# A hybrid encoder layer on eight cores: two sets of split weights, and W_out in the weight stream, for the cores with one to four blocks

### Which function is being tuned?

```python
D_MODEL, SEQ, CHUNK, PEER_HEADS, PEER_TOPK = 1024, 1024, 64, 8, 16
n1 = rmsnorm(x, norm_mix_w)
proj = einsum('bsd,de->bse', n1, w_in)      # 7 sections of 512 columns: q, f, i, g, dq, dk, dv
hg_out = hgrn2_group(q, f, i, g, lower_bounds, hgrn_norm_w)       # gated recurrence, 4 heads
da_out = diff_attention_group(dq, dk, dv, diff_lambda, diff_norm_w)  # chunk-causal, 4 heads
h = x + einsum('bse,ed->bsd', concat([hg_out, da_out]), w_out)
n2 = rmsnorm(h, norm_ffn_w)
# PEER: per token and head two lists of 128 sub-keys, 16 of 16384 experts
qh = n2 @ w_query ; s1, s2 = qh halves @ sub_keys
idx, top_s = top 16 of (top16(s1) + top16(s2))
y = h + sum over heads, k: softmax(top_s) * gelu(u[idx] . n2) * v[idx]
return rmsnorm(y, norm_final_w)
```

### Which lines change?

The change adds a flag, few, to the plan of a core; it is true on cores 1, 3, 5 and 7 (one to four blocks). Their versions hold the high and low parts of the weights in two sets that take turns by section, and raw chunks in twelve places. The second set lies in the halves of XH and XL that these cores do not fill. W_out becomes sections 7 and 8 of the same stream: it is loaded, rounded and subtracted chunk by chunk. The heads are taken between the sections G and DV as well as DK, all DV products come before the attention scores, and the buffers of DV, of the query weights and of the gather's ring lie elsewhere. The versions of five to eight blocks keep the order they had. GpSimd's program now also branches by core. The diff is cut to its core.

```diff
+WO_, RAW = 7, 12
...
+        self.few = tiles <= 4
...
+    def w_set(self, section):
+        return section % 2 if self.few else 0
     def w_free(self, c):
-        before, k = c // KD - 1, c % KD
+        before, k = c // KD - 1 - self.few, c % KD
+        if before < 0:
+            return None
         return k == KD - 1, (sum(s in ORDER[:before + 1] for s, _ in self.groups) if k == KD - 1
                              else before * (KD - 1) + k + 1)
...
+        W_HI, W_LO = [WH, at("WH2", 32, [P, KD, 512], F32R)], [WL, at("WL2", 64, [P, KD, 512], F32R)]
+        W_RAW = [WRAW[:, k, :] for k in range(KD)] + [at(f"WRAW{i}", 130 + 4 * i, [P, 512])[:, :] for i in range(RAW - KD)]
...
-        INP, DV = at("INP", 144, [P, TT, 512]), at("DV", 144, [P, TT, 512])
+        INP = at("INP", 144, [P, TT, 512])
+        DV = {few: at("DV" + "few" * few, kb, [P, 4 if few else TT, 512]) for few, kb in ((False, 144), (True, 152))}
...
-        WQ = [at(f"WQ{i}", kb, [P, KD, 512]) for i, kb in enumerate((96, 172, 32, 64))]
+        WQ = {few: [at(f"WQ{i}{'few' * few}", kb, [P, KD, 512]) for i, kb in enumerate(places)]
+              for few, places in ((False, (96, 172, 32, 64)), (True, (16, 48, 172, 96)))}
...
-        UV = [at(f"UV{i}", kb, [P, 2 * D]) for i, kb in enumerate((16, 24, 48, 56, 80, 88, 112, 120))]
+        UV = {few: [at(f"UV{i}{'few' * few}", kb, [P, 2 * D]) for i, kb in enumerate(places)]
+              for few, places in ((False, (16, 24, 48, 56, 80, 88, 112, 120)), (True, (32, 40, 64, 72, 80, 88, 112, 120)))}
...
                     sp.dma_start(dst, src).then_inc(consts_in, 16)
                 for dst, src in ((masks[:, :, :], level_masks), (kmask[:, :], key_mask)):
                     sp.dma_start(dst, src).then_inc(masks_in, 16)
-                for c in range(KD, 7 * KD):
-                    wait_all(sp, low_parts(c - KD))
-                    load_w(c)
+                if p.few:
+                    for c in range(KD, 9 * KD):
+                        if c >= RAW:
+                            wait_all(sp, low_parts(c - RAW))
+                        s, k = c // KD, c % KD
+                        src = w_in[:, ORDER[s], k, :] if s < WO_ else w_out[:, s - WO_, k, :]
+                        sp.dma_start(W_RAW[c % RAW], src).then_inc(w_raw_in[c % RAW], 16)
+                else:
+                    for c in range(KD, 7 * KD):
+                        wait_all(sp, low_parts(c - KD))
+                        load_w(c)
...
-                sp.wait_ge(proj_done, p.group[DV_, min(3, p.tiles - 1)] + 1)
-                for i in range(2):
-                    sp.dma_start(WO[i][:, :, :], w_out[:, i, :, :]).then_inc(wo_in[i], 16)
+                if not p.few:
+                    sp.wait_ge(proj_done, p.group[DV_, 3] + 1)
+                    for i in range(2):
+                        sp.dma_start(WO[i][:, :, :], w_out[:, i, :, :]).then_inc(wo_in[i], 16)
                 sp.wait_ge(proj_done, len(p.groups))
                 for i in (0, 1, 2, 3):
-                    if i == 1:
+                    if i == (2 if p.few else 1):
                         sp.wait_ge(at_tr, HEADS)
-                    sp.dma_start(WQ[i][:, :, :], w_q[:, i, :, :]).then_inc(wq_in[i], 16)
+                    elif i == 3 and p.few:
+                        sp.wait_ge(wo_done, 2)
+                    sp.dma_start(WQ[p.few][i][:, :, :], w_q[:, i, :, :]).then_inc(wq_in[i], 16)
...
+                def heads_few():
+                    turn_own(1, 7)
+                    project(DK_, 0)
+                    project(DK_, 1)
+                    hg_score(0)
+                    project(DK_, 2)
+                    pe.wait_ge(q_own, 2)
+                    hg_score(1)
+                    project(DK_, 3)
+                    hg_output(0)
+                    project(G_, 0)
+                    hg_output(1)
+                    hg_score(2)
+                    project(DV_, 0)
+                    hg_score(3)
+                    for g in range(1, min(3, p.tiles)):
+                        project(DV_, g)
+                    hg_output(2)
+                    if p.tiles > 3:
+                        project(DV_, 3)
+                    hg_output(3)
...
+                if p.few:
+                    heads_few()
+                else:
+                    heads_many()
...
                 for g in range(4):
-                    if g < p.tiles:
+                    if not p.few:
                         project(DV_, g)
                     att_scores(g)
...
                     for i in range(2):
-                        pe.wait_ge(wo_hi, 2 * part + i + 1)
-                        pe.wait_ge(wo_lo[part], i + 1)
-                        for j in range(4):
-                            k = 4 * part + j
-                            pe.matmul(bank(i), MTH[:, k, :], WOH[part][:, j, half(i)], start=k == 0, stop=False)
-                            pe.matmul(bank(i), MTH[:, k, :], WOL[i][:, k, :], start=False, stop=False)
+                        if p.few:
+                            wait_all(pe, low_parts((WO_ + i) * KD + ks[-1]))
+                            hi, lo = W_HI[p.w_set(WO_ + i)], W_LO[p.w_set(WO_ + i)]
+                            w_out_hi = {k: hi[:, k, :] for k in ks}
+                        else:
+                            pe.wait_ge(wo_hi, 2 * part + i + 1)
+                            pe.wait_ge(wo_lo[part], i + 1)
+                            lo = WOL[i]
+                            w_out_hi = {k: WOH[part][:, k - 4 * part, half(i)] for k in ks}
+                        for k in ks:
+                            pe.matmul(bank(i), MTH[:, k, :], w_out_hi[k], start=k == 0, stop=False)
+                            pe.matmul(bank(i), MTH[:, k, :], lo[:, k, :], start=False, stop=False)
                         pe.wait_ge(mt_lo, part + 1)
-                        for j in range(4):
-                            k = 4 * part + j
-                            mm = pe.matmul(bank(i), MTL[:, k, :], WOH[part][:, j, half(i)], start=False, stop=k == KD - 1)
+                        for k in ks:
+                            mm = pe.matmul(bank(i), MTL[:, k, :], w_out_hi[k], start=False, stop=k == KD - 1)
                         if part == 1:
...
                 def split(c):
-                    act.wait_ge(w_raw_in[c % KD], 16 * (c // KD + 1))
-                    if c >= KD:
+                    raw = c % (RAW if p.few else KD)
+                    act.wait_ge(w_raw_in[raw], 16 * (c // (RAW if p.few else KD) + 1))
+                    if p.w_free(c):
                         all_groups, count = p.w_free(c)
                         act.wait_ge(proj_done if all_groups else w_used, count)
-                    act.copy(WH[:, c % KD, :], WRAW[:, c % KD, :]).then_inc(w_hi, 1)
+                    act.copy(W_HI[p.w_set(c // KD)][:, c % KD, :], W_RAW[raw]).then_inc(w_hi, 1)
...
+                def heads_few():
+                    split_section(DQ_)
+                    decay(0)
+                    split_section(DK_)
+                    decay(1)
+                    take(DQ_, 0)
+                    take_own(1, DQ, 7, 1.0)
+                    state()
+                    split_section(G_)
+                    decay(2)
+                    split_section(DV_)
+                    decay(3)
+                    take(G_, 0)
+                    take(DV_, 0)
+                    for k in range(KD):
+                        split(WO_ * KD + k)
+                    for g in range(1, p.tiles):
+                        take(DV_, g)
+                    head_norms()
...
                 for g in range(4):
-                    if g < p.tiles:
+                    if not p.few:
                         take(DV_, g)
                     probabilities(g)
+                    if p.few:
+                        for k in (2 * g, 2 * g + 1):
+                            split((WO_ + 1) * KD + k)
                 for g in range(4):
                     if 4 + g < p.tiles:
                         take(DV_, 4 + g)
                     take_turned(g)
-                    if g == 1:
+                    if g == 1 and not p.few:
                         split_out(0)
-                split_out(1)
+                if not p.few:
+                    split_out(1)
                 act.wait_ge(mt_tr, 1)
...
+                def split(c):
+                    i, k = p.w_set(c // KD), c % KD
+                    dve.wait_ge(w_hi, c + 1)
+                    dve.tensor_tensor(W_LO[i][:, k, :], W_RAW[c % (RAW if p.few else KD)], W_HI[i][:, k, :].bitcast(F32), ALU.subtract
+                                      ).then_inc(w_lo["dve"], 1)
...
+                def heads_few():
+                    differences(0)
+                    split_section(DQ_)
+                    differences(1)
+                    split_section(DK_)
+                    dve.wait_ge(masks_in, 32)
+                    dve.wait_ge(q_own, 1)
+                    decayed_queries(0)
```

(154 more changed lines are left out.)

121 lines of the change are left out of this document (33 added, 88 removed).

### What did one profiled run look like?

How to read it: one execution, slowest core, us unless ns; L and a number is a source line. 1 busy time by engine, 2 the same in 40 slices (tenths; PEclk the granted TensorE clock), 3 DMA queues, 4 the chain that set the end, 5 groups by cost and what they waited for, 6 DMA issues and landing times.

```text
span 674.3 us, 6373 instructions; the slowest of 8 cores (585.0 to 674.3 us)
## 1 busy us (share of the span) xinstructions
PE 544.7 (81%) x2060; PEld 339.9 (50%) x2060; DVE 380.1 (56%) x789; ACT 260.4 (39%) x610; POOL 196.0 (29%) x167
## 2 busy tenths in 40 slices
PE   8998999999999999649669479489389396498880
PEld 6886778988766897525235135135134142143230
DVE  3946953587455423883664663653754744854550
ACT  5936126500464452142342333333342333443341
POOL 4204002511220050414424224243243243155320
PEclk9989999999999999969979979979989889799996
DMA  8924302500160749799999999999999999999981
GB/s 228 280 79 127 124 0 76 175 1 0 49 202 6 245 165 327 235 311 329 343 339 344 341 333 338 339 343 344 330 338 344 341 341 371 424 382 424 423 358 45
DMA packets 32311, 170.93 MB, mean 254 GB/s; under 512 B 3968, under 2 KB 4480, under 8 KB 15360
## 3 DMA queue, kind: packets, MB, share of 16 engines
q0 software_dynamic: 18720, 134.23, 55.5%
q1 hardware_dynamic: 13536, 36.07, 17.1%
HBM read 169.76 MB, written 0.52 MB: 253 GB/s over the span
## 4 chain that ended last, share of the span: by engine, by line
PE 43%; DMA 32%; DVE 16%; issue 4%; ACT 3%; SPq 1%; POOL 0%; DVEq 0%; ACTq 0%
DMA UV<-uv,IDX 29%; PE PS L649 14%; PE PS L373 12%; PE PS L370 9%; DMA WRAW<-w_in 2%; DVE WL L919 2%; DVE XL L880 1%; DVE SSQ L893 1%; DVE JUNK L1185 1%; PE PS L550 1%; PE PS L584 1%; PE PS L503 1%; PE PS L489 1%; DVE PROD L955 1%; ACT DIAG L851 1%
## 5 line engine op out<-in xcount | busy, mean ns | idle before, releaser
L649 PE MATMUL PS<-UV,DIAG 128*128 128x512 f32 x512 | 252.3, 637 | 98.2 <-ACT DIAG L851 97.4
L1185 DVE SCALAR_TENSOR_TENSOR JUNK<-UV,N 128x1024 f32<-128x1024 f32 x128 | 154.9, 1225 | 153.7 <-DMA UV<-uv,IDX 152.0
L649 PEld LDWEIGHTS PS<-UV,DIAG 128*128 128x128 f32 x512 | 97.3, 201 | 250.0 <-ACT DIAG L851 156.8
L1246 POOL DMA_INDIRECT UV<-uv,IDX x126 | 133.2, 1057 | 258.8 <-PE PS L649 222.5
L845 ACT ACTIVATE GELU<-DOT 128x1 f32<-128x1 f32 x128 | 25.9, 202 | 168.9 <-DVE JUNK L1185 168.9
L1212 POOL TENSOR_TENSOR WL<-WRAW,WH 128x512 fp32r<-128x512 f32 x26 | 38.4, 1485 | 121.9 <-ACT WH L675 121.5
L373 PE MATMUL PS<-WH,XH 128*128 128x512 f32 x152 | 61.2, 402 | 5.7 <-ACTq L689 1.7
L373 PE MATMUL PS<-WL,XH 128*128 128x512 f32 x152 | 59.4, 391 | 0.0
L373 PE MATMUL PS<-WH,XL 128*128 128x512 f32 x152 | 59.3, 390 | 0.0
L851 ACT ACTIVATE DIAG<-consts,COEF 128x128 f32<-128x128 f32 x128 | 51.4, 401 | 5.1 <-PE PS L649 1.0
L919 DVE TENSOR_TENSOR WL<-WRAW,WH 128x512 fp32r<-128x512 f32 x30 | 34.1, 1185 | 30.1 <-ACT WH L675 30.0
(11 more groups left out here) (211 smaller groups left out, 578.5 us busy)
## 6 DMA issues: line engine op xcount, KB each, us to landing
WRAW<-w_in SPq DMA_DIRECT2D x56, 256.0 KB, 4.9
WQ<-w_q SPq DMA_DIRECT2D x4, 2048.0 KB, 16.8
XRAW<-x_t SPq DMA_DIRECT2D x16, 256.0 KB, 7.3
WO<-w_out SPq DMA_DIRECT2D x2, 2048.0 KB, 12.3
UV<-uv,IDX POOLq DMA_INDIRECT x126, 16.3
SUB<-sub_t SPq DMA_DIRECT2D x2, 512.0 KB, 10.7
masks<-level_masks SPq DMA_DIRECT2D x1, 512.0 KB, 5.0
kmask<-key_mask SPq DMA_DIRECT2D x1, 512.0 KB, 6.3
```

The source lines that it names most:

```text
L649: mm = pe.matmul(bank(2 + i), DIAG[n % 4][:, :], UV[n % RING][:, D + i * 512:D + (i + 1) * 512], start=False, stop=n == SLOTS - 1)
L1185: dve.scalar_tensor_tensor(out=JUNK[n % 2][:, :], in0=UV[n % RING][:, 0:D], scalar=1.0, in1=N2[:, :], op0=ALU.mult, op1=ALU.mult, accum_ou ...
L1246: pool.indirect_dma_start(UV[n % RING][:, :], None, uv, bass.IndirectOffsetOnAxis(ap=IDX[:, n:n + 1], axis=0)).then_inc(uv_in[n % RING], 16)
```

### What were the times without the change?

| what | value |
|---|---|
| time, median of 3 runs (lowest, highest) | 679.62 us (678.53, 684.86) |
| profiled execution, its own time | 676.71 us |
| span of the slowest core, core 0 (8 blocks) | 674.3 us |
| cores 2, 4, 6 (7, 6, 5 blocks) | 657.8, 651.7, 650.1 us |
| cores 7, 5, 3, 1 (4, 3, 2, 1 blocks) | 633.2, 612.6, 593.8, 585.0 us |
| core 0: PE, DVE, ACT, POOL busy | 544.7, 380.1, 260.4, 196.0 us |
| core 0: HBM read | 169.76 MB, 253 GB/s over the span |
| core 0: the gathers' share of 16 DMA engines | 55.5% of the span |

### What happened to the run time?

Slower: a run takes 1.9% more time than it did.

| | before | after |
|---|---|---|
| time, median (lowest, highest), 4 executions each | 682.24 us (678.53, 689.24) | 693.82 us (691.86, 695.96) |
| ratio after/before, 95% interval | | 1.019, 1.0149 to 1.023 |
| span of core 0 in the profile | 674.3 us | 690.1 us |
| span of core 1 in the profile | 585.0 us | 563.2 us |

The change did to core 1 what it was built for, and core 0, whose order of work it does not touch, took 16 us longer. In some executions four cores together show a lower granted clock (core 0, when it is among them, near 0.85 and not 0.93) and take longer; the ratios leave those out, the medians do not.

What follows compares the result with a forecast made beforehand. Core 0 sets the end, its gather sharing memory bandwidth with core 1; core 1 ending about 25 us earlier gives 679.6 - 25 x 0.17 = 675.4 us. Likeliest 675.5 us, range 671.5 to 680.0 us.

Steps and rivals of the forecast that it cites:

- strongest way to the other side: Core 1's denser stream and twelve raw chunks take bandwidth from core 0's first loads: about 681 us; no separate chance given.
- some 4.2 us forecast: Core 0's end: core 1 ending 25 us earlier, times 0.17, taken off 679.6 us.
- the sum began with: Whole kernel: starting time 679.6 us, less 25 x 0.17, giving 675.4 us.
- Core 0 would keep its order of work: Core 0: only versions of one to four blocks change; GpSimd's new branch changes nothing in core 0's order.
- Core 1 would end about 25 us earlier: Core 1: 20 to 27 us net before the gather, plus a slightly faster gather, end it about 25 us earlier.
- some 40 us of W_out and of the G and DV sections: Core 1 before the gather: W_out's load, wait, cast and split, and 16 us for G and DV, can run beside the heads.
- the estimate of 20 to 27 us: Core 1's chain before the gather: net saving, as splits stretch the heads and attention becomes the chain itself.
- The other part, a gather that runs a little faster while core 0 still multiplies: Core 1's gather: starting earlier, it also runs a little faster; included in the about 25 us.
- Core 0 would gain 0.15 to 0.19 us for each microsecond by which core 1 ends earlier: Core 0's gather: a slot's 1.05 MB takes 3.06 us beside core 1, some 2.5 to 2.6 us after core 1 ends.
- the two rates that the forecast set against 343 GB/s: Core 0's gather: 343 GB/s while core 1 gathers, 401 after core 1 has ended, up to 422 just before.
- That the gain goes through the memory which the two cores share: Core 0's gather: nothing moved on core 1 lies on the ending path except through memory both share.

Runs made afterwards that it cites:

- core 1 held to 601, 603 or 641 us: Kernel after plus ScalarE copies behind core 1's result: 40 copies (601, 603 us) took 674.56 and 676.83 us, 80 copies (641 us) took 672.72 us.

### Why was the prediction wrong in its time and right in its mechanism?

**The measured 693.8 us comes from one slow DMA engine on core 0.** From about 635 us on, one of core 0's 16 DMA engines needed some 4.7 us for its share of a gather in place of 2.5 us (its 8 KB packets 0.617 us in place of 0.309 us). A gather is done when its slowest engine is, so the last one landed at 671.9 us, though 15 engines had finished it by 654.5 us. Before the change it landed at 656.9 us: 15.0 us, which is nearly all of the 15.8 us by which the span of core 0 grew, from 674.3 to 690.1 us. The same kernel timed again later had no such engine: its last gathers landed a median 10.9 us after issue and not 27.0 us, and it took 677.57 us against 682.24 us of the kernel before. That is read in one profile of the kernel in each timing; for the other executions only the times speak, 692.1 to 696.0 us in the first and at most 680.5 us in the later.

**The step that failed.** The prediction took core 0's end to follow from bytes and rate alone, with all 16 engines going at one pace to the last gather; its strongest way to the other side, 681 us, was again one of bandwidth. It had no term for one engine out of step, and its upper bound of 680.0 us left no room for 15 us. Up to there the forecast held in the same profile: the middle engines finished the last gather at 652.1 us and not 655.6 us, 3.5 us earlier, against some 4.2 us forecast. The trace of before could not have given that term: in it the 16 landings of each of the last 14 slots lie within 1.0 us (1.7 us for the v rows of the last). The later timing, without the slow engine, gave 677.57 us, inside the range of 671.5 to 680.0 us, though the kernel before stood at 682.24 us there and not at the 679.6 us that the sum began with.

**Core 0 would keep its order of work: right.** Its first gather was issued at 274.9 us after the change and at 274.1 us before.

**Core 1 would end about 25 us earlier: right.** It ended at 563.2 us and not 585.0 us (21.8 us), its last gather landing 23.2 us earlier; in the later timing it ended near 565 us against about 589 us. The 12.94 us wait for W_out and its 7.73 us split are gone from its chain, and the products with W_out begin 21.3 us earlier (130.7 against 152.0 us). Of the some 40 us of W_out and of the G and DV sections, half were saved, since the heads and the attention now carry the splits between them: the first gather landed 19.9 us earlier (159.2 against 179.1 us), just under the estimate of 20 to 27 us. The other part, a gather that runs a little faster while core 0 still multiplies, gave some 3 us more up to the last landing.

**Core 0 would gain 0.15 to 0.19 us for each microsecond by which core 1 ends earlier: right where the engines kept together, as far as the runs can tell.** Three comparisons, each within one timing and with core 1 ending at its own time, give it. The whole change in the later timing: 4.7 us for 24 us on core 1 (682.24 to 677.57 us), 0.19 us for one. The change on core 1 alone: 2.95 us for 23 us (679.10 to 676.15 us), 0.13. The kernel after against itself with core 1 alone put back: 6.5 us for 24 us (684.09 to 677.57 us), 0.27. So the runs allow 0.13 to 0.27. Of the two rates that the forecast set against 343 GB/s, 422 is the one of a core whose neighbour has stopped: core 1's last gather landed at 567.9 us before the change, and the 422 GB/s are those of 575 to 590 us. The 401 GB/s are a mean of 374, 402 and 426 GB/s in three stretches of 10 us from 590 us on; the first follows 11.3 us in which core 0 issued no gather (up to 591.9 us), so 0.15 us, which goes by the 401, is no price of the neighbour.

**That the gain goes through the memory which the two cores share: right.** Between 545 and 560 us core 0 moved 423 GB/s, where it had moved 342 before, with core 1's gathers just done and the six other cores still gathering at 324 to 346 GB/s. With the change on core 1 alone the kernel took 676.15 us against 679.10 us (ratio 0.9944). And with core 1 alone left old, it took 684.09 us against 682.24 us (ratio 1.0032, 1.0008 to 1.0055): the new versions of cores 3, 5 and 7 brought core 0 nothing, and may cost it a little. The Trainium skill, page "HBM Reference", section "Specifications (TRN2)", says that the two NeuronCores of a domain share its bandwidth and gives about 358 GB/s for each and about 425 GB/s for one alone; the traces agree, with 336 to 343 GB/s while both gather and 422 to 424 GB/s after core 1's last gather.

**What is open.** What slows the engine is not settled. It is not part of the change's code: the kernel before, with core 0's gathers made 17 us late, took 713.6 us and had one engine behind from 638 us on. It is not brought by core 1's early end alone: with the change on core 1 alone, done at 557.8 to 562.3 us, nine executions took at most 677.6 us (a tenth took 702.1 us at a granted clock of 0.858), and with core 1 alone put back, done at 582.6 to 586.5 us, three of four took 692.7 us or more and the one of them in the profile shows it. With core 1 held to 601, 603 or 641 us none of 18 executions had it, but neither had the kernel after in nine executions without a hold. Fourteen of the 18 ran on chips where no kernel showed it. On the chip of the other four, where some did, the kernel after with core 1 held was free of it in four of four executions and the kernel with core 1 put back in one of four, too few to tell. It comes with some executions, in shares that differ from one timing to the next, and no run separates the chip from whatever else differed between the timings. In the three profiles that have it, it began between 632 and 638 us, 49 to 72 us after core 1 had ended; in two it was over after some 40 us, and in the third the gathers were over first, after 37 us. Nor did it fall on all kernels of a timing alike. The kernel before, unchanged, also gathers past 635 us (to 656.9 us), but of its 54 executions only two took more than 689.2 us, both at a clock near 0.85; four of them stood beside the four of the kernel after in the first timing, and eight beside the kernels with core 1 put back and with core 0 late. So something in how a kernel runs may bring it on, and no run shows what. The Trainium skill, page "DMA: Bandwidth & Descriptors", section "Latency and other measured facts", tells of two of the 16 engines that are usually slower in GpSimd's own DMAs and gives contention at the ports of the descriptor rings as its best guess. No run here shows which engine it was or that those ports were busy; an engine that is slow in every run would not fit a slowness that starts at 635 us and is missing in other executions of the same kernel.

### What carries over to other kernels?

When a core that is not the slowest gets faster, price it by what it gives back to its neighbour on the same memory: here 0.13 to 0.27 us for 1 us, and only from the neighbour that shares it. When a slowdown shows up in code that the change did not touch, count how many engines are busy in the last windows before looking for a cause (0.06 of 16 engines is one), and time the kernel again, on another chip if there is one, before believing either sign: 1.019 and 0.9923 came from the same pair of programs. A ring of gathers that are each split over 16 engines completes at the pace of the slowest engine, while the total rate goes on looking full until the ring is used up.

### What did the runs show of the hardware that was not expected?

- One DMA engine of a core can drop to half its pace (0.617 us for 8 KB in place of 0.309 us) for some 40 us and come back, while the 15 others hold 0.309 us. Two profiles show the whole of it, from 632 to 674 us and from 638 to about 681 us, in two different kernels. The sum over all engines hardly shows it: 408 GB/s against 419 GB/s in the ten microseconds in which core 0 took half as many slots as before.
- A core that only computes does not hold its neighbour back: with core 1's ScalarE busy to 641 us, core 0 gathered at 421 to 426 GB/s between 600 and 640 us.
- One program differs from chip to chip by as much as the change is worth: the kernel before had a median of 677.8 and 679.1 us in two timings on one chip and 682.2 us on another.
